# First block: latent values and indexer weights from the feature-major slab

### What does this kernel compute?

```python
SEQ, D_MODEL, HEAD_DIM, IDX_HEADS, IDX_DIM = 512, 1024, 64, 8, 32
proj = xn @ w_in                      # (1, 512, 1024) @ (1024, 2988)
(sb_q, sb_k, sb_v, mb_q, mb_k, mb_v, fx_q, fx_k, fx_v, fx_f,
 ds_q, ds_k, ds_v, ix_q, ix_k, ix_w) = jnp.split(proj, IN_SPLITS, axis=-1)
...
isc = jax.nn.relu(jnp.einsum('bqhe,bke->bqhk', q_idx[:, t0:t1], k_idx[:, :t1]))
isc = jnp.einsum('bqh,bqhk->bqk', w_idx[:, t0:t1], isc)
_, idx = lax.top_k(jnp.where(admissible, isc, -jnp.inf), kk)
ks, vs = k[bi, idx], v[bi, idx]
...                                   # softmax over the kept keys, then p @ vs
```

### What was edited?

The second, token-major product of the latent slab goes. Its two pieces are multiplied once, feature-major, one in unit 10 and one in unit 11, and each releases its slot. ScalarE copies the rows of `ds_v`, `ix_k` and `ix_w` (and the unused others beside them) into an SBUF tile `latents` in unit 12, and makes the copies of keys in unit 13. In unit 14 TensorE transposes the four blocks of `latents` into PSUM, and in unit 15 ScalarE copies values and indexer weights out of it. The other pieces and their order stay as they are. In the ring of two PSUM slabs the transposes come between `fxq` and `fxk`, so that `fxk` takes the slab that `fxq` had.

```diff
-SB_BEHIND = ("mbq", "mbk", "mbv", "dsq", "ix", "dst", "fxq", "fxk")
+SB_BEHIND = ("mbq", "mbk", "mbv", "dsq", "ix", "dsf", "fxq", "fxk")
...
+    latents = area(S, gates_at)
...
-        def both_slots_fm(key, rhs):
-
-            assert used_at.n % 2 == 0
-            s = slab_start(key)
-            for p in range(2):
-                pe.wait_ge(split, 2 * used_at.n + 2 * p + 2)
-                ins = products(bank[2 * s + p][:, :], lambda w, i: w[:, p, i * P:i * P + P], rhs, wait=False)
-            ins.then_inc(*T.up("gemm", *key))
...
+        def latent_values():
+
+            s = slab_start(("dst",))
+            pe.wait_ge(*T.at("evac", "dsf"))
+            for i in range(TT):
+                ins = pe.transpose(bank[2 * s][:, i * P:i * P + P], latents[:, i * P:i * P + P], ident)
+            ins.then_inc(*T.up("gemm", "dst"))
+
         def behind(names, key, u):

             name = names[u // 2]
+            if u == 14:
+                latent_values()
...
-            elif name == "dst":
-                if u % 2 == 0:
-                    both_slots_fm(("dsf",), xk)
-                else:
-                    gemm_tm((name, *key), xk)
             else:
                 gemm_half((name, *key), xk, u % 2)
...
+        def latent_rows_in():
+            s = evac_start(("dsf",))
+            act.activation(latents[HD:P, :], bank[2 * s][HD:P, :], ACT.Copy).then_inc(*A.up())
+            act.activation(latents[0:HD, :], bank[2 * s + 1][0:HD, :], ACT.Copy).then_inc(*A.up())
+            act.activation(zlog[0:NH, 0:S], bank[2 * s + 1][HD:HD + NH, :], ACT.Copy).then_inc(*A.up())
+
         def latent_keys_in():
-            s = evac_start(("dsf",))
+            s = pair_of[("dsf",)]
             for a in range(2):
                 act.activation(dsk[a * HD:a * HD + HD, :], bank[2 * s][0:HD, :], ACT.Copy).then_inc(*A.up())
             for a in range(4):
-                act.activation(ixk[32 * a:32 * a + 32, :], bank[2 * s + 1][0:32, :], ACT.Copy).then_inc(*A.up())
-            act.activation(zlog[0:NH, 0:S], bank[2 * s + 1][HD:HD + NH, :], ACT.Copy).then_inc(*A.up("evac", "dsf"))
+                ins = act.activation(ixk[32 * a:32 * a + 32, :], bank[2 * s + 1][0:32, :], ACT.Copy)
+                ins.then_inc(*A.up(*(("evac", "dsf") if a == 3 else ())))

         def latent_values_in():
             s = evac_start(("dst",))
-            for b in range(2):
-                src = bank[2 * s + b][:, :].rearrange("p (i d) -> p i d", i=2)
-                dst = dsv[:, 2 * b:2 * b + 2, :]
-                act.activation(dst[:, :, 0:HD], src[:, :, HD:P], ACT.Copy).then_inc(*A.up())
-                act.activation(dst[:, :, HD:], src[:, :, P + 32:P + 40], ACT.Copy)\
-                    .then_inc(*A.up(*(("evac", "dst") if b else ())))
+            src = bank[2 * s][:, :].rearrange("p (i d) -> p i d", i=TT)
+            act.activation(dsv[:, :, 0:HD], src[:, :, HD:P], ACT.Copy).then_inc(*A.up())
+            act.activation(dsv[:, :, HD:], src[:, :, 32:40], ACT.Copy).then_inc(*A.up("evac", "dst"))
...
-                if u == 11:
+                if u == 12:
+                    latent_rows_in()
+                if u == 13:
                     latent_keys_in()
-                if u == 12:
+                if u == 15:
                     latent_values_in()
```

More of the change, by code:

```diff
@@ L2322, in _ @@
             tt(pr, z, pr, ALU.subtract, "score_used", "sb", u)
-            if u and u % 2 == 0 and SB_BEHIND[u // 2 - 1] != "dst":
+            if u and u % 2 == 0 and SB_BEHIND[u // 2 - 1] != "dsf":
                 w_in_out(SB_BEHIND[u // 2 - 1])
```

### What does the profiler show before the change?

One profiled execution on the slowest core, in us unless ns is written; L12 is line 12 of the kernel. 1 busy time (PEld: TensorE's weight loads), 2 busy tenths in 40 slices (PEclk: granted clock), 3 DMA queues, 4 the chain that ended last, 5 costly groups with the idle time before them and its releaser, 6 DMA issues.

```text
span 3184.5 us, 38413 instructions
## 1 busy us (share of the span) xinstructions
PE 3093.3 (97%) x14741; PEld 2496.9 (78%) x14741; DVE 1488.4 (47%) x2232; ACT 713.9 (22%) x1343; POOL 2208.3 (69%) x2524
## 2 busy tenths in 40 slices
PE   7999999999999999998899999999999998999998
PEld 5777677888888888886688888788888876888886
DVE  3347755677336531387653321533314776433214
ACT  3332222222111110233421110311102334211103
POOL 4546666999878877744377777777777443777775
PEclk9999999999999999999999999999999999999999
DMA  4212222333333333321123333233323211233332
GB/s 139 62 55 75 64 67 80 100 98 95 99 97 105 97 95 100 93 54 52 40 86 99 95 104 99 87 93 99 97 95 93 60 52 40 86 94 99 101 99 86
DMA packets 467567, 273.16 MB, mean 86 GB/s; under 512 B 20734, under 2 KB 463024, under 8 KB 467384
## 3 DMA queue, kind: packets, MB, share of 16 engines
q1 hardware_dynamic: 466328, 268.58, 28.5%
q10 hardware_dynamic: 1056, 2.12, 0.2%
HBM read 268.52 MB, written 2.12 MB: 85 GB/s over the span
## 4 chain that ended last, share of the span: by engine, by line
PE 81%; DVE 6%; ACT 1%; POOL 1%; issue 1%; DVEq 0%; POOLq 0%
PE bank L684 16%; PE bank L685 16%; PE bank L689 16%; PE bank L1116 6%; PE bank L1121 6%; PE bank L1115 6%; DVE arena L2096 3%; PE bank L718 1%; PE bank L1275 1%; PE bank L719 1%; PE bank L720 1%; PE bank L784 1%; PE bank L785 1%; POOL wl L649 1%; DVE arena L2105 1%; DVE nrm L2105 1%
## 5 line engine op out<-in xcount | busy, mean ns | idle before, releaser
L649 POOL TENSOR_TENSOR wl<-raw,wh 128x256 fp32r<-128x256 f32 x2016 | 1657.6, 853 | 42.0
L644 POOL TENSOR_SCALAR wh<-raw 128x1024 fp32r<-128x1024 f32 x504 | 552.2, 1096 | 912.5 <-PE bank L689 366.1
L684 PE MATMUL bank<-xh,wh 128*128 128x512 f32 x1568 | 618.1, 394 | 0.1
L685 PE MATMUL bank<-xl,wh 128*128 128x512 f32 x1568 | 611.6, 390 | 0.0
L2096 DVE TENSOR_TENSOR arena<-arena 128x512 f32<-128x512 f32 (+2 forms) x485 | 419.3, 881 | 74.9 <-ACT arena L1702 14.2
L2096 DVE TENSOR_TENSOR arena<-bank,nrm 128x512 f32<-128x512 f32 x236 | 152.4, 686 | 513.4 <-PE bank L689 513.0
L689 PE MATMUL bank<-xh,wl 128*128 128x512 f32 x1568 | 390.4, 389 | 0.6 <-POOL wl L649 0.6
L684 PEld LDWEIGHTS bank<-xh,wh 128*128 128x128 f32 x1568 | 295.1, 188 | 71.5 <-issue 4.6
L685 PEld LDWEIGHTS bank<-xl,wh 128*128 128x128 f32 x1568 | 295.0, 188 | 61.4 <-issue 1.2
L689 PEld LDWEIGHTS bank<-xh,wl 128*128 128x128 f32 x1568 | 294.2, 188 | 62.1 <-POOL wl L649 1.0
L684 PE MATMUL bank<-arena_rounded,wh 128*128 128x512 f32 x816 | 318.8, 391 | 1.8 <-DVE arena L2096 1.8
(11 more groups left out here) (334 smaller groups left out, 4229.2 us busy)
## 6 DMA issues: line engine op xcount, KB each, us to landing
raw<-in_ffn_w_gate SPq DMA_DIRECT2D x176, 256.0 KB, 3.1
raw<-in_ffn_w_up SPq DMA_DIRECT2D x176, 256.0 KB, 3.0
raw<-in_ffn_w_down SPq DMA_DIRECT2D x176, 256.0 KB, 2.9
raw<-in_w_in SPq DMA_DIRECT2D x158, 256.0 KB, 3.1
raw<-in_w_up SPq DMA_DIRECT2D x88, 256.0 KB, 3.1
raw<-in_w_gate SPq DMA_DIRECT2D x64, 256.0 KB, 3.0
raw<-in_w_out SPq DMA_DIRECT2D x48, 256.0 KB, 3.0
raw<-in_w_down SPq DMA_DIRECT2D x44, 256.0 KB, 2.9
```

The lines of the kernel that those rows point to most:

```text
L644: pool.tensor_scalar(wh[:, s, :], raw[:, s, :], 1.0, 0.0, ALU.mult, ALU.add).then_inc(split, 1)
L649: ins = pool.tensor_tensor(wl[:, s, c], raw[:, s, c], wh[:, s, c].bitcast(F32), ALU.subtract)
L684: pe.matmul(psum, cols(wh, i), xhi, start=(i == 0), stop=False)
L685: pe.matmul(psum, cols(wh, i), xlo, start=False, stop=False)
```

### How long did it take before?

| | before |
|---|---|
| measured, median of 3 | 3187.96 us |
| profiled execution, span | 3184.5 us |
| TensorE matmul busy | 3093.3 us (97%), 14741 instructions |
| TensorE weight load busy | 2496.9 us (78%) |
| VectorE busy | 1488.4 us (47%) |
| ScalarE busy | 713.9 us (22%) |
| GpSimd busy | 2208.3 us (69%) |
| TensorE's share of the chain that ended last | 81% |

### What happened to the run time?

About level: a run takes 0.38% less time than it did.

| | before | after |
|---|---|---|
| measured, median | 3187.52 us (4 runs, 3186.76 to 3188.55) | 3173.34 us (4 runs, 3171.46 to 3181.69) |
| ratio, 95% interval | | 0.9962 [0.9949, 0.9975] |
| profiled execution, span | 3184.5 us | 3172.8 us |
| TensorE matmul busy | 3093.3 us, 14741 instructions | 3082.6 us, 14649 |
| TensorE weight load busy | 2496.9 us | 2485.6 us |

The kernel is faster: by the ratio 12.1 us of 3187.52, with an interval of 8.0 to 16.3 us. The median itself is 14.2 us lower. The spans of the two profiled executions differ by 11.7 us, and TensorE's busy time by 10.7 us.

The account below looks back on a forecast made before the run. The prediction took TensorE as setting the pace in the stick-breaking stage: 11.7 us removed less 0.7 us of transposes gives 11.0 us off, from about 3187.8 us to a likeliest 3177.0 us, range 3173.5 to 3180.5 us.

Parts of the forecast that it names:

- TensorE's time for the removed product: Stick-breaking stage, TensorE busy without a gap: removing the latent slab's token-major product, 167.10 to 178.78 us, saves 11.7 us.
- The cost of the four transposes: Four added float32 128 x 128 transposes on TensorE cost 0.66 us, as for unit 14's probabilities; entered as 0.7 us.
- The net: TensorE's sum in the stick-breaking stage: 11.7 - 0.7 = 11.0 us less, expected to come off the end.
- The other engines give nothing back: ScalarE's moved copies should fit or cost some tenths; no TensorE wait hangs on GpSimd's split; the PSUM wait is mostly hidden.
- the moved copies of keys: ScalarE, unit 13: 1.19 + 2.42 = 3.6 us uncovered; exponential would end at 194.3 us, TensorE uses it at 194.45 us.
- The way to no gain: Uncovered ScalarE copies delay the last three units' exponentials by 3.6 us each; 10.8 us return, time stays about 3187.8 us.
- GpSimd's earlier split of the next weights: GpSimd, idle while both slots were held, can split fxq pieces earlier, but no wait of TensorE hangs on that.
- The PSUM slab that `fxk` now shares with `fxq`: fxk's product must wait for VectorE to empty the slab; turned blocks and transposes going first should hide most of this.
- The predicted time and its range: Whole kernel: likeliest 3177.0 us, range 3173.5 to 3180.5 us; chance of faster by over 0.2% is 0.91.

### Why was the prediction right?

- **The main cause, TensorE's time for the removed product: right.** The prediction took TensorE as saturated in this stage and counted the token-major product at its 11.7 us. With that product alone put back into the changed kernel, unit 11 grew by 11.51 us and the kernel stood at 3190.27 us, a ratio of 1.0008 [0.9999, 1.0016] to the kernel before. So the 96 matmuls are the gain, at the pitch that they had: 0.12 us each, in a stretch where TensorE's only wait is one of 0.3 us at its end, with and without the product.
- **The cost of the four transposes: too high.** It was put at 0.7 us, from the record of the four transposes of a unit's probabilities. That record holds the tail in which the next matmul already runs. From the first transpose of the probabilities to the first product behind it, unit 14 took 0.42 us before and 0.85 us with the four new transposes in between, so they hold TensorE for 0.43 us. The records of the four are 272 ns each, 1.09 us in sum: they overlap, and a train costs much less than the sum of its records. The Trainium skill, in "TensorE: Matmul & The Clock Gate", section "Part 4: PE-mode transpose", gives about 275 ns for one transpose of 128 x 128 in bf16 inside a kernel; the 272 ns of the float32 records here agree with it.
- **The net: right, 11.0 us.** The stretch from the start of unit 10 to the first product behind this stage, that of `fxv`, went from 54.58 to 43.57 us, 11.01 us less, in the first profile, and to 43.58 us in a second one. The size agrees to a tenth partly by luck, because both terms were high by 0.2 to 0.3 us and cancelled.
- **The other engines give nothing back: right, but for ScalarE only by 0.9 us, and with one step off.** The prediction added all of the moved copies of keys, 3.6 us, to the exponential of unit 14 and called it tight, due 0.15 us ahead of its use. It came 0.92 us ahead: the distance shrank by 2.86 us, not by 3.6, because ScalarE had waited 0.72 us for scores in that unit and this wait went. Making the copies of the keys twice (3.6 us more on ScalarE) brought a wait of 2.74 us on TensorE, which is 3.6 - 0.9. The way to no gain that the prediction feared, 10.8 us given back through late exponentials in the last three units, did not come: in the changed kernel TensorE waits for no exponential there.
- **GpSimd's earlier split of the next weights brings nothing: right.** With both weight slots of the changed kernel held to the end of unit 11, as they were before the change, the split began 6.6 us later and the stretch stayed at 43.58 us. The PSUM slab that `fxk` now shares with `fxq` brought no wait either: the only one in the stretch is the 0.3 us at its end.
- **The predicted time and its range: what it left out is the clock's scatter.** The sum gave 3177.0 us, with 3173.5 to 3180.5 us as the range, and the first median was 3173.34 us, 0.2 us under it. The ratio of those runs, 0.9962, stands for 12.1 us and that of a second timing, 0.9964 [0.9950, 0.9978], for 11.5 us, both around the sum's 11.0. The sum starts from the median of three runs of the kernel before, which lay within 1.8 us, and has no term for how far runs differ; fifteen later runs of that kernel lay between 3183.46 and 3191.01 us. This scatter goes with the mean granted clock of each run: nine runs at 0.992 or 0.993 took at most 3186.74 us, six at 0.989 to 0.991 at least 3188.12 us. Three of the first four runs of the changed kernel had 0.992 or 0.993 (3171.46 to 3174.09 us) and the fourth 0.989 (3181.69 us); the clock of the first four runs of the kernel before (3186.76 to 3188.55 us) is not known. That a lower clock in them makes the 3 us between the medians' 14.2 and the traces' 11.0 is likely, and not shown.

### What carries over to other kernels?

Where an engine is busy without a gap and the others wait for it, price the work by the distance from its first start to the start of what follows, and expect just that much back; records that overlap are no price. When the long product that goes was also the cover for another engine's work, find the new deadline of that work in the trace and count the slack: here a busy share of 23% for ScalarE hid a slack of 0.9 us. And judge a change of some 10 us in 3200 by the stretch in two traces, and by runs of like granted clock, as well as by medians: three runs within 1.8 us of each other said little about the next fifteen, which spread over 7.6 us.

### What did the runs show of the hardware?

The clock of TensorE fell in places that differ from run to run, and some of the falls had no wait ahead of them. In the run with the token-major product put back, these are the windows of 5 us from 340 us on (columns: length, then busy time of TensorE's matmuls, weight loads, VectorE, ScalarE and GpSimd, granted clock, DMA share, GB/s):

```profile
340.00:345.00 5.00, 5.00 (x21) 3.15 (x20) 3.60 (x9) 1.80 (x5) 4.31 (x6) 1.00 0.22 67
345.00:350.00 5.00, 5.00 (x19) 2.54 (x19) 3.96 (x8) 0.87 (x3) 2.66 (x4) 0.66 0.29 90
350.00:355.00 5.00, 5.00 (x15) 3.13 (x15) 3.81 (x10) 2.01 (x5) 1.08 (x2) 0.65 0.00 1
355.00:360.00 5.00, 5.00 (x24) 4.17 (x24) 4.56 (x9) 0.00 (x0) 2.83 (x4) 1.00 0.20 61
```

and TensorE's timeline inside of them:

```profile
344.29 1.12 PE L1068 MATMUL bank<-arena 4*128 4x512 f32 x2
345.34 0.66 PE L841 MATMUL bank<-arena 128*64 128x128 f32 x8
345.93 0.55 PE L902 MATMUL bank<-const,arena 128*128 128x128 f32 x3
346.40 1.88 PE L994 MATMUL bank<-arena 64*128 64x512 f32 x2
...
349.69 0.63 PE L686 MATMUL bank<-op_lo,wh 128*128 128x512 f32 x1
...
355.80 0.39 PE L686 MATMUL bank<-xl,wh 128*128 128x512 f32 x1
```

The profile has TensorE busy for all of 5.00 us, and the granted clock is at its lower level (1.2 GHz, 0.50 of full) for most of two windows, whose means are 0.66 and 0.65, so that a 512-column matmul takes 0.63 instead of 0.39 us. Ahead of the fall stand matmuls over 4 rows, over 64 rows or with 64 columns, and transposes. The same sequence stands ahead of two more falls without a wait: near 340 us with the copies of the keys made twice (0.66 from 340 to 345 us), and in the second profile of the changed kernel:

```profile
295.00:300.00 5.00, 5.00 (x12) 3.94 (x13) 3.80 (x11) 1.66 (x5) 0.00 (x0) 0.50 0.36 105
```

The kernel before and the changed one, in their first profiles, have a clock of 1.00 from 100 to 370 us. So that sequence does not bring the fall each time, what decides is not shown, and a busy share of 100% in the profile is no promise of the full clock.

After the 2.74 us wait that the doubled copies made, the clock is seen low as well: 0.50 in the 3 us from 187 us on.

```profile
185.00:187.00 2.00, 0.00 (x0) 0.00 (x0) 0.49 (x1) 1.94 (x4) 2.00 (x4) 0.98 0.00 0
187.00:190.00 3.00, 2.95 (x11) 2.75 (x12) 2.33 (x3) 1.17 (x3) 0.59 (x1) 0.50 0.41 96
190.00:195.00 5.00, 5.00 (x22) 4.02 (x22) 0.00 (x0) 0.06 (x1) 0.00 (x0) 0.97 0.16 47
```

That wait cost 4.33 us in all: 2.74 us of waiting, 7.95 - 6.42 = 1.53 us of slower matmuls behind it, and 0.06 us elsewhere. The Trainium skill, in "TensorE: Matmul & The Clock Gate", section "HAM oscillation — how this bites in real kernels", describes a clock that drops while TensorE waits for operands by DMA and is paid for again at each such wait. This run agrees in the drop behind its one wait, which was for ScalarE, while the falls without a wait show that in this kernel it also happens without one.
